# Row sums of the spatial weights by bfloat16 products over three parts, and new orders on every engine of a hybrid mixer layer

## The edit

The spatial bias: VectorE masks the weights in float32 (`W32`) and casts them to bfloat16 (`Wb`) as before. GpSimd now subtracts the cast from the float32 weights, casts what is left to a second bfloat16 part and the rest to a third. TensorE multiplies a square of bfloat16 ones with each of the three parts, so that every row of the bank holds the sums. VectorE forms C = sums * b + b_s, with b as a column (`lnbc`, four more columns of `par`) and b_s broadcast over the partitions by DMA straight into C_P and C_S (512 KB instead of 4 KB). The parts lie in `vhat[2]`, `Vt[2]`, `vhat[3]`, `Vt[3]`.

```diff
-            def prepare():
+            def prepare(k):
+                bk = proj_bank(("C", k))
                 w.wait_ge(g_one, 2)
-                w.wait_ge(d_prep, 80)
-                w.wait_ge(v_wc, 4)
-                for key, W32, row, done, read in (...):
-                    bk = proj_bank(key)
-                    w.on(e.matmul(banks[bk][:], ones1[:], row, start=True, stop=False), *room(bk))
-                    freed[bk] = (read, 1)
-                    for h in range(4):
-                        mm = e.matmul(banks[bk][:, hs(h)], b_bc[:, hs(h)], W32[:, hs(h)], start=False, stop=(h == 3))
-                    mm.then_inc(done, 1)
+                w.wait_ge(*room(bk))
+                w.wait_ge(v_wc, 2 * k + 2)
+                for n, part in enumerate(((WcTb, WbdTb)[k], Wmid[k], Wlo[k])):
+                    mm = w.on(e.matmul(banks[bk][:], one_sq[:], part[:], start=(n == 0), stop=(n == 2)), g_split, 3 * k + 3)
+                mm.then_inc(t_c, 1)
+                freed[bk] = (v_c, 4 * k + 4)
...
+            def split(k):                                   # GpSimd
+                W32, Wb = ((WcT32, WcTb), (WbdT32, WbdTb))[k]
+                w.on(e.tensor_tensor(W32, W32, Wb[:], ALU.subtract), v_wc, 2 * k + 2).then_inc(g_split, 1)
+                w.on(e.tensor_scalar(Wmid[k][:], W32, 1.0, 1.0, ALU.mult, ALU.mult), g_split, 3 * k + 1).then_inc(g_split, 1)
+                w.on(e.tensor_tensor(Wlo[k][:], W32, Wmid[k][:], ALU.subtract), g_split, 3 * k + 2).then_inc(g_split, 1)
...
+            def spatial_bias(k):                            # VectorE; before on ScalarE, two copies out of PSUM
+                w.wait_ge(d_bias, 32)
+                C, R = (C_P, C_S)[k], banks[bank_of[("C", k)]]
+                for h in range(4):
+                    w.on(e.scalar_tensor_tensor(C[:, hs(h)], R[:, hs(h)], lnbc[:, h:h + 1], C[:, hs(h)], ALU.mult, ALU.add), t_c, k + 1).then_inc(v_c, 1)
```

The orders: the lists of all five engines are new, in the first two rounds, in the repeated round and at the end. The starts of the lists, and the ends that matter here:

```diff
 tensor
-            xT(0), xT(1), F(0, 0), F(0, 1), xT(SI), FS(), Q(0, 0), QS(), Q(0, 1), xT(2), xT(3), F(1, 0), ZA(0, 0), F(1, 1), Q(1, 0), ZA(0, 1), ZAS()
+            xT(0), xT(1), F(0, 0), xT(SI), F(0, 1), FS(), QS(), Q(0, 0), xT(2), Q(0, 1), xT(3), ZAS(), F(1, 0), Q(1, 0), ZA(0, 0), F(1, 1), Q(1, 1)
...
-            o_u(0), I(2), scores(1), V(3), I(3), prepare(), state(1, 0), o_u(1), mix(0), ...
+            ... V(SI), scores(0), I(0), prepare(0), scores(1)
+            I(1), o_u(0), I(SI), V(2), prepare(1), I(2), I(3), mix(0), V(3), ...
 scalar
-            xsq(0), xsq(1), bounds(), cast(0, 0), cast(0, 1), xsq(SI), F(0, 0), F(0, 1), cast(1, 0), cast(1, 1), FS(), xsq(2), ln(0), cast(2, 0)
-            lnS(), cast(2, 1), QS(), Q(0, 0), Q(0, 1), xsq(3), ...
+            xsq(0), xsq(1), cast(0, 0), bounds(), cast(0, 1), xsq(SI), xsq(2), cast(1, 0), F(0, 0), F(0, 1), cast(1, 1), FS(), lnS(), ln(0), xsq(3)
+            Q(0, 0), cast(2, 0), QS(), cast(2, 1), Q(0, 1), ...
...
-            vh(14), fsq(13), U(7, 1), osq(14), vh(15), fsc(13), ZB(7, 0), ZB(7, 1), ZA(7, 0), osq(15), ZA(7, 1), fsh(14), fsq(14), fsc(14), fsh(15)
-            fsq(15), fsc(15)
+            fsq(13), vh(14), U(7, 1), osq(14), ZB(7, 0), ZB(7, 1), vh(15), osq(15), ZA(7, 0), ZA(7, 1), fsh(14), fsc(13), fsq(14), fsc(14), fsq(15)
+            fsh(15), fsc(15)
 gpsimd
-            resets(), ones(), xnn(0), zeros(), xnn(1), xnn(SI), xnn(2), xnn(3), gQS(), gKS(), gK(0), gKh(0), gKhS(), gQ(0), vpow(0), PmS(), vpow(1)
+            resets(), zeros(), ones(), xnn(0), xnn(1), xnn(SI), xnn(2), xnn(3), gK(0), gQ(0), gKS(), gQS(), gKhS(), gKh(0), split(0), vpow(0)
+            vpow(1), split(1), vpow(SI), gP(0), ...
...
-            yg(13), gP(7), mixB(14), rpow(15), mixB(15), vout_last(), fpow(14), yg(14), fpow(15), yg(15)
+            fpow(13), gP(7), mixB(14), rpow(15), vout_last(), mixB(15), yg(13), fpow(14), yg(14), fpow(15), yg(15)
 sync
-            xl(0), par_in(), xl(1), weights(0), xl(SI), weights(1), xl(2), weights(2), xl(3), weights(3), prep_in(), weights(4), weights(5)
-            mask_in(), xl(4), weights(6), weights(7), weights(8), const_in(), xr(0), xl(5), ...
+            xl(0), xl(1), par_in(), weights(0), xl(SI), xl(2), weights(1), xl(3), weights(2), weights(3), mask_in(), weights(4), weights(5)
+            prep_in(), weights(6), bias_in(), weights(7), weights(8), const_in(), xl(4), ...
```

The waits: where an instruction needs a semaphore, more of them now carry the wait themselves (`w.on`) instead of following a wait instruction of its own (`w.wait_ge`); this goes for casts, logs, squares, keys and DMA issues. For example:

```diff
-                w.wait_ge(v_kk, r + 1)
-                log_of(Tt, a_ln)
+                log_of(Tt, v_kk, r + 1, a_ln)
...
-                w.wait_ge(g_y, y + 1)
-                    ld(y_rows(i), xres[y % 3][:], d_y[y % 3])
+                    ld(y_rows(i), xres[y % 3][:], d_y[y % 3], g_y, y + 1)
```

More of the change, by code:

```diff
@@ L177, in build_nc @@
         resetP, resetS = reset[:, 0:1024], reset[:, 1024:1152]
-        par = sb("par_sb", [128, 104])
-        idb = par[:, 40:104].bitcast(BF16)
+        par = sb("par_sb", [128, 108])
+        idb = par[:, 44:108].bitcast(BF16)
+        lnbc = par[:, 40:44]
         ngc, ghn, gln, mcol = par[:, 0:8], par[:, 16:20], par[:, 20:24], par[:, 24:40]
@@ L234, in cast_of @@
             return v_cast, 5 * gi + mine.index(c) + 1
-        d_par, d_prep, d_mask, d_const, d_vp, d_vs, d_sp = (sem(n) for n in ("d_par", "d_prep", "d_mask", "d_const", "d_vp", "d_vs", "d_sp"))
+        d_par, d_prep, d_bias, d_mask, d_const, d_vp, d_vs, d_sp = (sem(n) for n in ("d_par", "d_prep", "d_bias", "d_mask", "d_const", "d_vp", "d_vs", "d_sp"))
         d_xin = [sem("d_xin%d" % k) for k in range(2)]
@@ L243, in build_nc @@
         d_w = [sem("d_w%d" % k) for k in range(NSLOT)]
-        g_one, g_reset, g_zero, v_lb, a_lb, v_wc, t_cP, a_cP, t_cS, a_cS = (sem(n) for n in (
-            "g_one", "g_reset", "g_zero", "v_lb", "a_lb", "v_wc", "t_cP", "a_cP", "t_cS", "a_cS"))
+        g_one, g_reset, g_zero, v_lb, a_lb, v_wc, g_split, t_c, v_c = (sem(n) for n in (
+            "g_one", "g_reset", "g_zero", "v_lb", "a_lb", "v_wc", "g_split", "t_c", "v_c"))
         a_cast, v_cast = sem("a_cast"), sem("v_cast")
@@ L515, in tensor @@
+            ZB(0, 0), scores_sample(), ZBS(), U(0, 0), ZA(0, 1), V(0), ZB(0, 1), V(1), U(0, 1), US(), V(SI), scores(0), I(0), prepare(0), scores(1)
+            I(1), o_u(0), I(SI), V(2), prepare(1), I(2), I(3), mix(0), V(3), ZA(1, 0), onT(0), ZA(1, 1), state(1, 0), mix(1), o_u(1), ZB(1, 0)
+            state(1, 1), out(0, 0), xT(4), out(0, 1), ZB(1, 1), state(1, 2), U(1, 0), onT(1), U(1, 1), state(1, 3), out(1, 0), xT(5), out(1, 1)
             for r in range(2, NR - 1):
                 (a, b), (c, d), (n0, n1), s = TILES[r - 1], TILES[r], following(r), SI if r == SQ else None
-                mix(s), o_turn(r), scores(a), F(r, 0), F(r, 1), scores(b), o_u(a), state(r, 0), ZA(r, 0), onT(s), Q(r, 0), out(s, 0), out(s, 1)
@@ L518, in tensor @@
[L518 to L521, removed]
@@ L522, in tensor @@
-            ZB(7, 1), onT(14), mix(14), o_u(15), ZA(7, 1), mix(15), out(14, 0), onT(15), out(14, 1), out(15, 0), out(15, 1)
+                mix(s), o_turn(r), F(r, 0), scores(a), F(r, 1), scores(b), o_u(a), state(r, 0), ZA(r, 0), onT(s), mix(a), Q(r, 0), Q(r, 1)
+                out(s, 0), out(s, 1), onT(a), ZB(r, 0), o_u(b), mix(b), state(r, 1), ZA(r, 1), out(a, 0), out(a, 1), state(r, 2), ZB(r, 1), onT(b)
+                U(r, 0), U(r, 1), xT(n0), V(c), V(d), state(r, 3), I(c), out(b, 0), xT(n1), out(b, 1), I(d)
@@ L524, in scalar @@
+            F(7, 0), scores(12), F(7, 1), o_u(12), scores(13), Q(7, 0), mix(12), Q(7, 1), mix(13), onT(12), I(14), o_u(13), out(12, 0), out(12, 1)
+            V(14), I(15), U(7, 0), onT(13), V(15), out(13, 0), out(13, 1), scores(14), U(7, 1), o_u(14), scores(15), ZB(7, 0), ZB(7, 1), mix(14)
+            ZA(7, 0), o_u(15), ZA(7, 1), mix(15), onT(14), out(14, 0), onT(15), out(14, 1), out(15, 0), out(15, 1)
         def scalar(e):
@@ L530, in cast @@
                     k = 8 * gi + c
-                    w.wait_ge(d_w[k % NSLOT], 16 * (k // NSLOT + 1))
+                    w.wait_ge(d_par, 16)
                     if gi < 7:
                         g = W_ORDER[gi]
-                        w.on(e.activation(w_in_sb[:, c, 512 * g:512 * g + 512], wst[k % NSLOT], AF.Copy, scale=ngc[:, c:c + 1]), d_par, 16).then_inc(a_cast, 1)
+                        o, gain = w_in_sb[:, c, 512 * g:512 * g + 512], ngc[:, c:c + 1]
                     else:
                         hf = gi - 7
-                        gain = ghn[:, c:c + 1] if c < 4 else 1.0
-                        w.on(e.activation(w_out_sb[:, c, 512 * hf:512 * hf + 512], wst[k % NSLOT], AF.Copy, scale=gain), d_par, 16).then_inc(a_cast, 1)
+                        o, gain = w_out_sb[:, c, 512 * hf:512 * hf + 512], ghn[:, c:c + 1] if c < 4 else 1.0
+                    w.on(e.activation(o, wst[k % NSLOT], AF.Copy, scale=gain), d_w[k % NSLOT], 16 * (k // NSLOT + 1)).then_inc(a_cast, 1)
             def xsq(i):
@@ L559, in FS, with log_of @@
                 w.on(e.activation(f2(TtS), psum((G_F, SI)), AF.Tanh, scale=0.5), t_FS, 1).then_inc(a_FS, 1)
-            def log_of(T, done):
```

(57 more changed lines are left out.)

132 lines of the change are left out of this document (58 added, 74 removed).

## The program it belongs to

```python
h = _rms_norm(x, norm_g)
q, f, i, z_a, u, v, z_b = jnp.split(jnp.einsum('bld,de->ble', h, w_in), splits, axis=-1)
# group A: gated recurrence, 4 heads of 128
forget = lbr + (1.0 - lbr) * jax.nn.sigmoid(f);  k = 1.0 - forget
o_a, s_new = _hgrn2_chunked(silu(q), log(forget), k, i, s0)
o_a = _rms_norm(o_a, hgrn_norm_g) * jax.nn.silu(z_a)
# group B: spatial gating, chunks of 128 positions, 4 heads of 128
v_n = _layer_norm(jax.nn.gelu(v), sgu_ln_g, sgu_ln_b)
mix = jnp.einsum('hts,bnshe->bnthe', tril(w_s), v_n) + b_s.T[None, None, :, :, None]
o_b = jax.nn.gelu(u) * mix * jax.nn.silu(z_b)
out = x + jnp.einsum('ble,ed->bld', concat[o_a, o_b], w_out)
y = _rms_norm(out, final_norm_g)          # outputs: y, s_new, v_n of the last chunk
```

## Baseline

| what | value |
|---|---|
| time, median of 3 runs | 381.6 us (380.17 to 382.78) |
| profiled execution: its own time, and the span of its 8 cores | 378.55 us; 373.0 to 376.3 us |
| TensorE matmul busy | 328.3 us, 87% of the span |
| VectorE, ScalarE, GpSimd busy | 266.5, 261.8, 209.5 us |
| DMA | 57.26 MB, mean 152 GB/s |
| chain that ended last | PE 43%, ACT 14%, POOL 12%, DVE 11%, DMA 10%, issue 8% |

### Its profile

The page is one execution under the profiler, slowest core; times in us unless marked ns, Lnnn a source line. Parts: engine busy times, 40 slices in busy tenths (PEclk is TensorE's granted clock), DMA queues, the critical chain, the costliest instruction groups (busy, mean ns, idle before and its releaser), DMA issues.

```text
span 375.9 us, 8049 instructions; the slowest of 8 cores (373.0 to 376.3 us)
## 1 busy us (share of the span) xinstructions
PE 328.3 (87%) x2808; PEld 234.6 (62%) x2808; DVE 266.5 (71%) x591; ACT 261.8 (70%) x519; POOL 209.5 (56%) x188
## 2 busy tenths in 40 slices
PE   0376499989899899999999999999999999999971
PEld 0265398644676787478756875677648775845940
DVE  0348597789745997789867996768369836798653
ACT  3349869955636799379956996487838992795922
POOL 4313570055274457834873387717984589438773
PEclk9999598999899999999999999999999999999997
DMA  7989989996343626251645154500631053110163
GB/s 200 314 277 265 334 228 288 299 276 211 95 146 91 214 85 218 74 189 57 203 133 170 58 177 136 165 1 3 218 103 73 2 168 113 61 52 0 65 213 117
DMA packets 36907, 57.26 MB, mean 152 GB/s; under 512 B 2818, under 2 KB 20098, under 8 KB 36868
## 3 DMA queue, kind: packets, MB, share of 16 engines
q1 hardware_dynamic: 36868, 56.76, 48.5%
HBM read 42.85 MB, written 13.89 MB: 151 GB/s over the span
## 4 chain that ended last, share of the span: by engine, by line
PE 43%; ACT 14%; POOL 12%; DVE 11%; DMA 10%; issue 8%; SPq 1%; POOLq 0%; DVEq 0%; ACTq 0%
PE bank L332 19%; PE bank L470 12%; PE bank L354 7%; POOL xres L1074 4%; DMA gu<-w_out 3%; DMA mixT<-w_out 3%; ACT Tt L563 2%; ACT xres L698 2%; DVE xres L934 2%; ACT L563 2%; DMA xres<-xp 2%; POOL rsf L1066 2%; DVE vrs L817 1%; PE bank L317 1%; ACT L587 1%
## 5 line engine op out<-in xcount | busy, mean ns | idle before, releaser
L332 PE MATMUL bank<-hT,w_in_sb 128*128 128x256 bf16 x1280 | 154.4, 280 | 5.7 <-DVE w_in_sb L749 4.6
L332 PEld LDWEIGHTS bank<-hT,w_in_sb 128*128 128x128 bf16 x1280 | 126.5, 100 | 24.8 <-issue 6.5
L470 PE MATMUL bank<-w_out_sb,mixT 128*128 128x512 bf16 x272 | 61.8, 379 | 2.7 <-POOL mixT L1099 2.1
L354 PE MATMUL bank<-w_in_sb,hT 128*128 128x512 bf16 x256 | 59.0, 380 | 0.0
L470 PEld LDWEIGHTS bank<-w_out_sb,mixT 128*128 128x128 bf16 x272 | 26.1, 98 | 32.9 <-POOL mixT L1099 2.4
L1074 POOL TENSOR_TENSOR xres<-xres,gf_bc 128x1024 f32<-128x1024 f32 (+1 forms) x17 | 38.6, 2270 | 11.8 <-ACT xres L698 11.8
L354 PEld LDWEIGHTS bank<-w_in_sb,hT 128*128 128x128 bf16 x256 | 24.4, 98 | 25.9 <-issue 0.5
L639 ACT ACTIVATE vhat<-gv,vrs 128x512 bf16<-128x512 f32 x16 | 12.4, 806 | 35.6 <-DVE vrs L817 35.5
L934 DVE TENSOR_TENSOR xres<-bank,xres 128x512 f32<-128x512 f32 x34 | 23.3, 686 | 18.9 <-PE bank L470 17.0
L1060 POOL TENSOR_TENSOR rso<-rso,mhalf 128x4 f32<-128x4 f32 x17 | 17.7, 1040 | 28.4 <-DVE rso L889 28.3
L1099 POOL TENSOR_TENSOR mixT<-t1all,gu 128x512 bf16<-128x512 bf16 x16 | 18.5, 1154 | 25.6 <-DVE t1all L912 25.4
(11 more groups left out here) (180 smaller groups left out, 712.5 us busy)
## 6 DMA issues: line engine op xcount, KB each, us to landing
xin<-xp SPq DMA_DIRECT2D x16, 512.0 KB, 6.1
xres<-xp SPq DMA_DIRECT2D x16, 512.0 KB, 6.0
yp<-xres SPq DMA_DIRECT2D x14, 512.0 KB, 3.1
xres<-w_in SPq DMA_DIRECT2D x20, 256.0 KB, 7.1
s0buf<-s SPq DMA_DIRECT2D x16, 256.0 KB, 3.9
ss_o<-s0buf SPq DMA_DIRECT2D x16, 256.0 KB, 2.6
mixT<-w_in SPq DMA_DIRECT2D x8, 256.0 KB, 7.4
s0buf<-w_in SPq DMA_DIRECT2D x5, 256.0 KB, 7.9
```

Source lines behind the costliest of these rows:

```text
L332: mm = w.on(e.matmul(banks[bk][:, bl * 256:(bl + 1) * 256], w_in_sb[:, c, col:col + 128], hT[r % 2][:, c, :], start=(c == 0), stop=(c == 7 ...
L354: mm = w.on(e.matmul(banks[bk][:], src[:, c, :], w_in_sb[:, c, 512 * g:512 * g + 512], start=(c == 0), stop=(c == 7)), *room(bk))
L470: mm = w.on(e.matmul(banks[bk][:], mixT[yo(i) % 2][:, c, :], w_out_sb[:, c, 512 * hf:512 * hf + 512], start=(c == 0), stop=(c == 7)), g_mi ...
```

## A guess before measuring

TensorE was taken to bound the kernel nearly everywhere after the start. Gains of 3.5 (products), 3.5 (start) and 0.5 (rounds) made 7.5 us, less 1.5 for new waits: 375.6 us, between 370.5 and 382.5.

## Timing with the edit

The edit saved 3.1% of the run time.

The changed kernel takes 0.9689 of the time before, with a 95% interval of 0.9645 to 0.9733; on 381.6 us that is 369.7 us, 11.9 us less. (The median of all its runs, 375.25 us, holds two in which cores of one die ran at a lower clock; the ratio leaves them out and rests on the other two.) Its profiled execution took 370.72 us, and its cores' spans were 359.1 to 369.2 us. The forecast was 375.6 us with a range of 370.5 to 382.5, so the time fell out of the range on the fast side.

The account below looks back on a forecast made before the run.

Parts of the forecast that it names:

- The products, forecast at 3.5 us: Spatial bias on TensorE: float32 products hold it 4.93 us, six bfloat16 ones cost 1.4; gain 3.5 us, all on the path.
- The rival that was named: GpSimd's six splitting passes hold back normalised tiles, TensorE stalls near 85 us, time 386 us; slower by over 1%: 0.09.
- The start, forecast at 3.5 us: TensorE idles 7.40 us ahead of tile 3's transposes; earlier loads and squares, moved memsets and ZA return 3.5 us.
- The rounds, forecast at 0.5 of at most 5.6 us: From 130 to 340 us TensorE is busy 204.39 of 210.00 us; new orders return at most 5.6, counted 0.5.
- 1.5 us off for new waits: Deduction of 1.5 us from the summed gain of 7.5 us, for waits the change might add; no place named.
- The end, forecast as level: Last stretch, TensorE busy 26.74 of 36.00 us: a gain and a loss there were counted as cancelling.
- the gain and the loss named for it: At the end: output products start somewhat sooner; against it, the last tile's 0.61 us half square stands on the last chain.
- The square that the forecast calls the full one: At the end, on the last chain: the square behind which the last tile's half square of 0.61 us now stands.

## Afterwards

### Why the prediction was too cautious, and wrong about the products

The measured outcome is 11.9 us less (ratio 0.9689), where 6.0 were forecast. Its main cause is the order of the work, not the new way to the bias: with the old bias put back into the changed kernel the ratio was 0.9676. The larger part of the order's worth lies in the start, the smaller in the repeated rounds, and the waits that now ride on their instructions add a third part, 3.2 us. What made the forecast too small is the start, put at 3.5 us where 5.8 to 8.9 are measured, with the rounds put at 0.5 and the carried waits at nothing; the products, put at 3.5 us, gave none and hid a part of that. Point by point:

- **The products, forecast at 3.5 us "all on the path": this step failed.** The mechanism was read rightly as far as TensorE goes: ten float32 products held it 4.93 us, six bfloat16 ones took 1.6. But the time came out no shorter. The new bias alone, in the old order, made the kernel 0.8% slower (1.0078, interval 1.0055 to 1.0101), and in the new order it made no difference that the runs resolve (0.9689 with it, 0.9676 without). What failed is the step from "TensorE is saturated at this line" to "less work here is less time". Behind the last weights TensorE was busy 12.32 of 17 us with the new products and 16.52 with the old ones (core 2): the saved time turned into waits for `on`, VectorE's normalised output tile (2.6 us), and for `Vt`, its copy of a projected tile (2.2 us in two waits), most likely because VectorE was busy 33.47 us of the 39 before that, against 27.97. It now also forms the bias (2.2 us), and its casts took longer while GpSimd split the weights (five of them 2.5 us more together). The rival that was named, GpSimd's splits holding the first tiles back, was real in kind: in the new order it used up the products' gain, and in the old order 3.0 us more than that. Which of the split, the forming and the place of the products costs how much was not tried.
- **The start, forecast at 3.5 us: mis-sized.** The kernel with the old lists in the rounds and all else new, the carried waits and the new bias too, gained 10.9 us (ratio 0.9713), and its start took 105.7 us against 111.8 and 114.6 in two executions of the old one. The forecast looked at one wait of 7.40 us and took half off, since an x tile ahead of a weight group holds the group back. That price was not paid: the last cast came between 87 and 91 us in every kernel, 87.0 before and 89.1 after. What counts, as the records read, is how much of TensorE's work is still undone when the last weights are in. With the last cast at 89.1 us in both, TensorE had stood idle 30.3 us by then in the old order (the kernel with only the rounds new) and 25.4 us in the changed kernel: it had worked 4.9 us longer. With the old float32 bias in both, the new order had 25.1 us of idle time up to tile 4 and the old one 31.4 us. From the last cast to tile 4 the old start took about 25 us and the new one 17, a part of which is work moved behind the mark (up to 3.5 us).
- **The clock.** It was not priced. In the kernel before the granted clock falls from 1.00 to 0.50 inside the idle stretch that begins near 34 us, and stays there until about 46 us. This looks like a cause of the start's gain, since the changed kernel had 0.50 there for at most 6.8 us and the kernel before for 6.8 to 10.2 us. It is not: in the kernel before, with its idle stretch of 7.4 us filled by 28 spare products, the clock stayed at 1.00 there on four cores and fell for only 3.4 us on the other four, and the time was level (1.0003, interval 0.9969 to 1.0037). The Trainium skill, "TensorE: Matmul & The Clock Gate", section "What's actually happening", says that the clock is gated by how busy the array has been, and halved by default. This trace agrees on the first: the clock falls in idle time and is back once TensorE works again. It does not show the second at its own start, where the record reads 1.00 although TensorE's first product comes at 8.59 us. It shows beside it that a halved clock costs only where the engine has work (3.98 us in the 8 us at 0.50).
- **The rounds, forecast at 0.5 of at most 5.6 us: mis-sized.** The bound of 5.6 us held and the share of it was a guess. The order alone took the idle time between tiles 4 and 14 from 6.9 us to 3.1 and, with all of the change, to 1.9; alone it was worth 5.3 us (0.9862, interval 0.9804 to 0.9921). The idle time was made of small gaps, some of them at the same place of round after round (on core 0 one of 0.9 us, for ScalarE's `s0b`, stood at 126.0, 165.0 and 203.9 us, and one of 0.6 us, for `sza`, 7 us behind each), and a change of neighbours in the lists removed them; the changed kernel has none of over 0.7 us there on that core. Beside the new start the new rounds moved the ratio only from 0.9713 to 0.9689, within the intervals.
- **The carried waits, not priced at all.** With them put back as separate instructions in the changed kernel the ratio was 0.9773 and not 0.9689: they give 3.2 us. By the records they act in the rounds (191.9 us from tile 4 to tile 14 without them, 189.9 with them) and behind (67.8 and 67.1), and not in the start (105.9 and 106.0).
- **1.5 us off for new waits.** New waits came, at the bias, and are in the first point.
- **The end, forecast as level.** It came out level: from tile 14 on it took 67.6 us before and 67.1 after, and 67.8 with the new order and the old waits. Whether the gain and the loss named for it cancelled was not told apart. The square that the forecast calls the full one is itself of half a tile, since the last two tiles are squared in halves.

The parts measured alone come to more than the whole: 10.9 and 5.3 us make 16.2, against 11.9. Their intervals are 2.3 us wide to each side. The 10.9 hold the carried waits too, which act in the rounds. And the time is that of the slowest core: in the changed kernel's profiled execution core 3 took 369.2 us, with the median of the spans at 363.4; with the old rounds put back these were 368.5 and 367.4, so the median core gained 4.0 us by the new rounds and the slowest none. Core 3 had a wait of 2.2 us near 186 us, with the clock at 0.61 in the four microseconds from 188. Why one core falls into it and others don't was not tried.

What each piece of the new start gives (earlier x tiles, earlier squares, the sample's ZA, the casts) was not told apart either; the start was only ever tried as a whole, and never without the carried waits or the new bias or the new rounds.

### What to carry to other kernels

A saturated engine is not enough for "less work here is less time": look at whether the engines that feed it keep up just behind that place, and count what the cheaper form puts on them. Here 3.3 us less on TensorE (4.93 to 1.6) cost 5.5 us more on VectorE and 6.9 on GpSimd, and gave nothing. Less than half of VectorE's 5.5 us was new work of its own (2.2 us); casts that ran beside GpSimd's new passes took longer.

Where inputs stream in at the DMA's pace, the time of the start is set by the work still undone when the last input is ready. The Trainium skill, "Perfetto Trace Analysis", section "Optimization Strategy", recommends interleaving regimes with different limits; here the last cast stayed at 87 to 91 us under every order, and a new order before it took 5.8 to 8.9 us off the start.

Small waits that recur in the rounds are cheap to remove by order: on one core 5.4 us of them became 0.9, and the kernel gained 5.3. Look at the slowest core as well as at the median: beside the new start the same order still gave the median core 4.0 us, but one core with a wait of its own hid it.

Before busy or idle times of two executions are compared, their granted clocks have to be: at 0.83 TensorE was busy for 20.00 of 20 us where, at 1.00 and with the same order, it was busy for 19.21 and waited for the rest.

### What the runs showed of the hardware

- The granted clock has a third value beside 1.00 and 0.50. In the profiled execution of the kernel before, TensorE ran at 0.81 while it was busy all the time; the seven other profiled executions had no stretch at 0.81 on any core. Core 4, kernel before:

```profile
58.00:62.00 4.00, 4.00 (x33) 3.32 (x31) 1.50 (x2) 3.53 (x7) 0.00 (x0) 0.81 1.00 288
```

  The Trainium skill, "TensorE: Matmul & The Clock Gate", section "Seeing it yourself", states a limiter of 13/16 of the clock once three cores of a die run dense matmuls. This trace agrees on the value, 0.81; on its being held while the load lasts it does not, as here it came and went while TensorE stayed busy, and seven of eight profiled executions with nearly the same work never showed it. In this case the measurement decides.
- VectorE's cast of a 128x512 block from float32 to bfloat16 depends on what GpSimd does meanwhile. Over the eight cores of the kernel before, the 413 casts of weights with no GpSimd instruction of 512 or more elements per partition beside them took at most 0.50 us. The 57 that such an instruction overlapped for more than half of their time took 1.43 us in the median and up to 2.37. In the changed kernel these are 414 casts of at most 0.49 us, and 83 with a median of 1.25 us and again up to 2.37. GpSimd instructions on a single column did no harm: two casts of 0.48 us on core 2 ran beside one. This is read from what overlapped what; that casts lengthened where the split came in, and not where it was put back, speaks for it, but no run moved one GpSimd instruction alone.
